# Layer 2 of a mixture-of-experts block: a pair's up weights requested in halves of the channels

## The diff under test

In the second layer alone (`if l`), the pair's up weights are requested in two halves of the channels: first half of w1 and w3 for both experts, then the second half, each request 512 KB in runs of 4 KB per partition. The pair's up product waits for the first half at its start and for the second half in mid-product. When it has used the first half, it counts up `s_half`, and SyncE then requests the next pair's first half; the second half is requested when the product has ended. One semaphore is renamed and another takes over its duty elsewhere.

```
+                def pair_half_in(pair, h):
+                    cols = slice(h * 2 * D // 2, (h + 1) * 2 * D // 2)
+                    for b in range(2):
+                        for a, src in ((0, "w1"), (1, "w3")):
+                            rows = ins[src][l, bass.ds(pair[b], 1), :, :].rearrange("a (p k) n -> p (a k n)", p=P)
+                            sp.dma_start(w13r[b][:, a, cols], rows[:, cols]).then_inc(e_w[l][h], 16)
+
                 pair = [expert_of(0, b) for b in range(2)]
                 for b in range(2):
-                    up_in(pair[b], b)
+                    if l:
+                        pair_half_in(pair, b)
+                    else:
+                        up_in(pair[b], b)
...
                                 pair = [expert_of(ii * UNR + (u + 1), b) for b in range(2)]
+                                if l:
+                                    sp.wait_ge(s_half, ii * UNR + (u + 1))
+                                    pair_half_in(pair, 0)
                                 sp.wait_ge(e[l]["up"], ii * (2 * UNR) + (2 * u + 3))
-                                for b in range(2):
-                                    up_in(pair[b], b)
+                                if l:
+                                    pair_half_in(pair, 1)
+                                else:
+                                    for b in range(2):
+                                        up_in(pair[b], b)
...
                     pe.wait_ge(z["h_ready"], i + 1)
-                    for b in range(2):
-                        pe.wait_ge(e_w[l][b], rounds * 32)
+                    if l:
+                        pe.wait_ge(e_w[l][0], rounds * 64)
+                    else:
+                        for b in range(2):
+                            pe.wait_ge(e_w[l][b], rounds * 32)
                     for k in range(KD):
                         if k == KD // 2 and between:
                             between()
+                        if k == KD // 2 and l:
+                            pe.wait_ge(e_w[l][1], rounds * 64)
                         for b in range(2):
                             c = slice(b * HALF, (b + 1) * HALF)
                             last = mm(bank[0][c, :].rearrange("p (a n) -> p a n", a=2), xTe[0][:, k, c], w13[b][:, k, :, :],
                                       start=k == 0, stop=k == KD - 1)
+                        if k == KD // 2 - 1 and l:
+                            last.then_inc(s_half, 1)
                     last.then_inc(z["up"], 1)
```

More of the change, by code:

```diff
@@ L347, in hybrid_block_kernel @@
         s_csil = sem("csil_ready")
-        s_xin = sem("x_plus_pos")
+        s_half = sem("first_half_of_pair_up")
         s_par = sem("params_in")
@@ L556, in post_norm_rows @@
             def post_norm_rows(l, g, b, which):
[L557 to L560, removed]
+                sp.wait_ge(s_lnrow_free, which + 1)
                 sp.dma_start(lnrow[:, 0, :], ins[g][l:l + 1, :].to_broadcast([P, D])).then_inc(s_lnrow, 16)
@@ L1816, in _ @@
                         link(V.tensor_tensor(xres[:, t, :], xres[:, t, :], lnrow[:, t, :], ALU.add))
-                    dve.sem_inc(s_xin, 1)
+                    dve.sem_inc(s_lnrow_free, 1)
                 def u2_norm(i):
@@ L2074, in _ @@
                                 i_.then_inc(s_lnrow_free, 1)
-                                dve.wait_ge(s_lnrow_free, which + 1)
+                                dve.wait_ge(s_lnrow_free, which + 2)
                             else:
```

## The computation

```
for i in range(DEPTH):                      # 2 layers
    ...                                     # state-space and Fourier mixer, norms
    m = _moe(u2, router_w[i], ..., w1[i], w3[i], w2[i], ws1[i], ws3[i], ws2[i])
    x = _post_norm(DEEPNORM_ALPHA * x + g2 * m, ln2_g[i], ln2_b[i])

def body(acc, blk):                         # one block of tokens of one expert
    tok, g, e = blk
    xb = h_pad[tok]
    hb = jax.nn.silu(xb @ w1[e]) * (xb @ w3[e])     # up: 1024 -> 256, twice
    return acc.at[tok].add((hb @ w2[e]) * g[:, None]), None   # down: 256 -> 1024
```

## The kernel as it stood

| what | value |
|---|---|
| time, median of 3 | 2659.12 us (2658.42 to 2659.25) |
| the profiled execution: time, span | 2661.48 us, 2659.6 us |
| TensorE busy over the span | 2498.9 us (94%) |
| DMA, mean over the span | 279 GB/s |
| chain that ended last: waiting for expert weights | 24% of the span |
| chain that ended last: line 1268, the pair's up product | 14% of the span |
| second layer's loop, 2100 us on: TensorE waits at line 1268 for weights | 29.0 us in 15 waits, longest 3.8 |
| second layer's loop, 2120 to 2600 us: DMA | 187.41 MB, mean 390 GB/s |

### One profiled run, no edit

How to read it: one execution, slowest core, us unless ns; L and a number is a source line. 1 busy time by engine, 2 the same in 40 slices (tenths; PEclk the granted TensorE clock), 3 DMA queues, 4 the chain that set the end, 5 groups by cost and what they waited for, 6 DMA issues and landing times.

```text
span 2659.6 us, 33761 instructions
## 1 busy us (share of the span) xinstructions
PE 2498.9 (94%) x11164; PEld 1569.3 (59%) x11164; DVE 974.6 (37%) x2253; ACT 539.8 (20%) x1186; POOL 232.8 (9%) x377
## 2 busy tenths in 40 slices
PE   6999999999999999999999899999997899999997
PEld 4778888888874343334333358778885334434343
DVE  1446533548165111111111386445717311111115
ACT  2134511335131110101111013234411111111110
POOL 0000000000000111111111000000000211111110
PEclk9999999999999999999999899999998999999999
DMA  9874445444466999999999674774453899999995
GB/s 325 266 224 139 149 136 166 158 143 155 157 216 233 403 417 402 407 404 402 407 408 413 261 268 143 241 239 153 140 186 117 336 385 396 390 398 391 380 389 223
DMA packets 294909, 742.37 MB, mean 279 GB/s; under 512 B 33510, under 2 KB 208750, under 8 KB 238496
## 3 DMA queue, kind: packets, MB, share of 16 engines
q1 hardware_dynamic: 268416, 691.04, 68.9%
q0 software_dynamic: 26400, 50.07, 5.0%
HBM read 734.88 MB, written 51.54 MB: 296 GB/s over the span
## 4 chain that ended last, share of the span: by engine, by line
PE 66%; DMA 25%; DVE 5%; SPq 2%; issue 1%; ACT 0%; DVEq 0%; ACTq 0%; POOLq 0%
DMA arena<-in_w 24%; PE psum L840 15%; PE psum L1268 14%; PE psum L1052 6%; PE psum L851 5%; PE psum L866 3%; PE psum L1125 3%; PE psum L1087 2%; PE psum L1083 2%; SPq L618 2%; PE psum L1137 2%; PE psum L721 2%; PE psum L1034 1%; PE psum L782 1%; PE psum L703 1%
## 5 line engine op out<-in xcount | busy, mean ns | idle before, releaser
L840 PE MATMUL psum<-arena 128*128 128x256 f32 x1984 | 445.5, 380 | 1.7 <-DMA arena<-in_w_in 0.9
L1268 PE MATMUL psum<-arena 128*64 128x512 f32 x1472 | 362.5, 637 | 78.8 <-DMA arena<-in_w 77.1
L840 PEld LDWEIGHTS psum<-arena 128*128 128x128 f32 x1984 | 371.9, 190 | 60.7 <-issue 5.8
L1125 PE MATMUL psum<-arena 128*128 128x512 f32 x832 | 378.2, 599 | 0.0
L2388 DVE COPY arena<-psum 128x512 f32<-128x512 f32 x91 | 63.0, 692 | 610.3 <-PE psum L1297 306.0
L1649 ACT ACTIVATE arena<-psum 128x512 f32<-128x512 f32 x92 | 54.9, 597 | 1053.2 <-PE psum L1137 586.6
L1268 PEld LDWEIGHTS psum<-arena 128*64 128x64 f32 x1472 | 112.7, 145 | 260.8 <-issue 252.6
L1125 PEld LDWEIGHTS psum<-arena 128*128 128x128 f32 x832 | 152.8, 193 | 156.1 <-issue 156.1
L1137 PE MATMUL psum<-arena 128*128 128x512 f32 x416 | 195.2, 613 | 5.6 <-DVE arena L2135 3.3
L1875 DVE SCALAR_TENSOR_TENSOR grow<-psum,par,grow 128x255 f32<-128x255 f32 (+1 forms) x304 | 136.1, 479 | 125.7 <-ACT grow L1460 120.1
L1052 PE MATMUL psum<-arena 128*128 128x256 f32 x768 | 173.2, 379 | 0.0
(11 more groups left out here) (338 smaller groups left out, 2580.6 us busy)
## 6 DMA issues: line engine op xcount, KB each, us to landing
arena<-in_w SPq DMA_DIRECT2D x414, 1024.0 KB, 13.2
arena<-in_w_in SPq DMA_DIRECT2D x92, 1024.0 KB, 5.1
arena<-in_w_ada SPq DMA_DIRECT2D x32, 1024.0 KB, 7.9
arena<-results SPq DMA_DIRECT2D x24, 1024.0 KB, 9.8
arena<-in_w_br_ssm SPq DMA_DIRECT2D x24, 768.0 KB, 4.5
arena<-in_w_ada SPq DMA_DIRECT2D x8, 2048.0 KB, 13.6
arena<-cumulated SPq DMA_DIRECT2D x36, 384.0 KB, 4.2
arena<-in_w_br_four SPq DMA_DIRECT2D x12, 1024.0 KB, 5.3
```

Of the source, the lines that this page charges most:

```text
L840: last = mm(o[:, a, :], w[:, k, a * P:(a + 1) * P], rhs[:, k, :], start=k == 0, stop=k == ks - 1, skip_group_check=True)
L1125: last = mm(o.rearrange("p (a n) -> p a n", a=2), lhs(k), w[:, k, :, :], start=k == 0, stop=k == KD - 1)
L1268: last = mm(bank[0][c, :].rearrange("p (a n) -> p a n", a=2), xTe[0][:, k, c], w13[b][:, k, :, :], start=k == 0, stop=k == KD - 1)
```

## Timing with the edit

New time over old: 1.003, so close to no change.

The changed kernel took 2668.58 us (median of 6 runs, 2663.45 to 2673.66) against 2659.18 us for the kernel before in the same comparison: a ratio of 1.003, interval [1.002, 1.004]. It is slower by about 8 us by the ratio, 9.4 us by the medians. 2649 us was predicted. The profiled execution took 2667.78 us with a span of 2665.9 us, 6.3 us more span than before.

A forecast was written before the change was run, and what follows sets the result against it. In the second layer's expert loop the transfers, not TensorE, were taken to set the pace. Gains of 13 and 2 us less 5 us for shorter packets made 10 us off: 2649 us, range 2636 to 2663.

The forecast's parts named there:

- the price of the packet: Second layer's pair up weights: 4 KB instead of 8 KB runs cost nothing to 1.0 us a step, estimated 0.3, 5 us in all.
- Dry spells: Expert loop: queues run dry before a pair's request; asking for the first half in mid-product gains 13 of 17 us.
- The last half product: End of the expert loop: the last pair product can begin on its first half, up to 3.6 us, 2 counted.
- The way to lose: Expert loop: 4 KB packets cost 1.0 us a step, two stalls a step keep TensorE's clock low; about 2666 us.

## Afterwards

### Why the prediction was wrong

**What happened.** The change is slower because each of its requests reads every other 4 KB of memory. With everything else of the change kept, but halves of the channels that lie together in memory, the kernel took 2657.3 us instead of 2668.58 us; by their ratios to the kernel before (0.9988 and 1.003) the gaps cost 11 us. With all of the pair's requests made only when the previous product had ended, as in the kernel before ("the old time"), the gaps cost 7 us (ratios 1.0049 and 1.0022). The packet records show most of it. In the change a 4 KB packet took 166.6 ns in the mean, without gaps 161.9: 4.7 ns on each of 18418 packets, shared by 16 engines, is 5.4 us, and the other weights' 8 KB packets add 2.5 us (332.7 against 329.2 ns). At the old time 10.6% of the pair's packets took 200 ns or more with gaps, 4.2% without, and the difference of the means, 9.0 ns, is 10 us of the engines' time (the recorded execution with gaps was the slowest of its six). Gaps as such are not enough: requests that read every other 8 KB, in 8 KB runs, cost nothing that can be measured (ratio 1.0001).

**The parts of the sum.** The prediction counted 13 us off for asking earlier, 2 us off for a last product that begins on its first half, and 5 us on for shorter packets. By the ratios, three terms make up the result ("early" is a first half requested in mid-product):

| term | from | us |
|---|---|---|
| request in mid-product, product in two parts | the matrices w1 and w3 as the two halves, 1 MB requests in 8 KB runs: 0.9965 | -9 |
| 512 KB requests in 4 KB runs, no gaps | 0.9988 against 0.9965 (early), 1.0022 against 1 (old time) | +6 |
| gaps | 1.003 against 0.9988 (early), 1.0049 against 1.0022 (old time) | +11, +7 |
| sum, early request | | +8 |

The early values add up to the change by the way they are formed (1.003 is its own ratio); the old-time values are the check on them, and agree for the small requests and, within the intervals, for the gaps.

**The step that failed: the price of the packet.** The prediction put 4 KB runs at "between nothing and 1.0 us a step", chose 0.3 us, 5 us in all, and read the upper bound from the software queue, whose rows are 4 KB. The two terms together are 17 us, or 0.95 us in each of 18 steps: the upper bound, not the estimate. The median alone would bear the estimate out: a 4 KB packet takes 159 ns, an 8 KB packet 309, so two short ones cost 9 ns more, which over some 9000 such pairs, shared by 16 engines, is 5 us. What the estimate left out is the tail of slow packets, and that this tail depends on which addresses a request reads. The diff shows it: `rows[:, cols]` takes the half of each 8 KB row, so the source has gaps. Neither of the two queue rows that the price was read from is of loads that skip every other 4 KB, so it had to be given a wide bound.

**Dry spells.** That the queues run dry before a request, and that asking earlier gains by it, was right; the size was too big. With 8 KB runs kept, the early request and the divided product together brought 9 us where 15 were counted. In that kernel the mean rate from 2120 to 2560 us is 396 GB/s against 389 before, and not the 405 that the prediction took for a loop without dry spells; short stretches of low rate stay. In the changed kernel the share of time in which the engines are busy rose from 0.96 to 0.99, but at the lower rate (384 GB/s against 390).

**The last half product.** The prediction counted on 2 us at the end. It was not there. TensorE's last rows in the changed kernel (start us, us, line, operation, count, and in brackets the idle time before and what ended it; line 1286 is the pair's up product, 1150 the alone one's down, 1138 the alone one's up):

```profile
2599.00 3.65 PE L1286 MATMUL psum<-arena 128*64 128x512 f32 x16
...
2603.02 3.65 PE L1286 MATMUL psum<-arena 128*64 128x512 f32 x16
2606.61 3.70 PE L1150 MATMUL psum<-arena 128*128 128x512 f32 x8
2611.65 3.70 PE L1138 MATMUL psum<-arena 128*128 128x512 f32 x8 [1.35 <-DMA arena<-in_w]
```

Neither half of the pair's last up product waits. The alone one's up product, whose weights are requested next, waits 1.35 us. The kernel before, at the same place (line 1268 is the pair's up product, 1137 the alone one's down, 1125 the alone one's up):

```profile
2595.04 3.65 PE L1268 MATMUL psum<-arena 128*64 128x512 f32 x16 [1.54 <-DMA arena<-in_w]
...
2599.06 3.65 PE L1268 MATMUL psum<-arena 128*64 128x512 f32 x16
2602.65 3.70 PE L1137 MATMUL psum<-arena 128*128 128x512 f32 x8
2606.18 3.60 PE L1125 MATMUL psum<-arena 128*128 128x512 f32 x8
```

There the pair's last up product waited 1.54 us and the alone one's up product did not. The wait moved; the two faster kernels with the early request, in 8 KB runs and without gaps, have it at the same place, 1.37 and 1.24 us. Where transfers set the pace, a consumer that starts earlier meets the next load sooner: over the loop TensorE's waits for weights grew from 33.4 to 43.4 us, 16.8 of them at the alone one's up product, where there had been none.

**The way to lose.** The prediction named 4 KB packets at the full 1.0 us a step, together with a low clock, and 2666 us. The price was right, 0.95 us; the clock had no part in it, being 0.99 of full speed in the loop after and 0.97 before. That 2666 us comes so near is partly luck: the prediction's own sum at 1.0 us a step gives 2662 us, its low clock made up the rest, and what made up the rest in fact was the smaller gain, 9 us and not 15.

**Two explanations that fell as the whole cause.** Short runs alone: with 1 MB requests that land in 4 KB runs and everything else as before, the ratio is 1.0006 [0.9996, 1.0015]. Small requests alone: with eight 512 KB requests in 8 KB runs over even and odd partitions the ratio is 1.0001 [0.9992, 1.001]. The Trainium skill, in "DMA: Bandwidth & Descriptors", section "Bandwidth", asks for requests of 1 MiB or more to reach three quarters of the peak rate or better. This kernel has several requests on their way at a time (nine in a step of 26 us, each landing 13.3 us after its issue by the median), and it shows no loss from the size alone: halving the pair's requests alone moved the time by nothing that can be measured (ratio 1.0001).

**What stays open.** Small requests and short runs together, without gaps, cost some 6 us, where neither alone showed a cost beyond its interval (at most 4 and 3 us). No run shows whether the two act on each other or only add up: the upper ends of the two intervals would do, and 4 KB packets are alike in requests of 1 MB and of 512 KB (means of 167.9 and 168.8 ns). Nor is it shown what in the path from memory makes the reads with gaps slow, or why gaps of 8 KB between 8 KB runs do not.

### What to carry to other kernels

When a load is cut in two, look at which addresses each request reads, not only at its size and run length: cut so that each part lies together in memory, and permute the other operand to match (here that turned a ratio of 1.003 into 0.9988). A profile prices only reads of a kind that it contains; for a new pattern of addresses, take the bound and not the middle. Where transfers set the pace, an earlier request is worth only the time in which the queues ran dry, and starting the consumer earlier moves its wait to the next load.

### What the runs showed of the hardware

- Reads of 4 KB with gaps of 4 KB: per percent of engine time in 480 us the weights' queue moved 1.88 to 1.90 MB in the three kernels with gaps, 1.915 to 1.94 in the three with 4 KB runs without gaps, and 1.94 to 1.96 in those with 8 KB runs over all parts of the partitions, one of which reads with gaps of 8 KB. With gaps, packets of 200 ns or more are more frequent where all requests wait for the product's end (10.6%) than where half of them go out earlier (3.7%).
- Requests that land in partitions 0 to 63 or 64 to 127 alone are far slower: with the pair's up requests cut into lower and upper partitions the kernel took 2882.04 us (ratio 1.0839), and 20% of the queue's 8 KB packets took 600 to 700 ns against a median of 309 ns before. Cut into even and odd partitions it took 2662.92 us (ratio 1.0001). The Trainium skill, in "SBUF — State Buffer", section "Door 1: The DMA port swizzle", says that bit 6 of the partition number chooses one of a cluster's two ports, so that partitions 0 to 63 reach 8 of the 16 ports. The trace agrees, with about twice the time for the slow packets; the ports themselves it does not show.
